# A hybrid decoder step with 32 experts: norms applied behind the projections, router work between jobs, and a reordered start of the first expert

**Profile.** The page is one execution under the profiler, slowest core; times in us unless marked ns, Lnnn a source line. Parts: engine busy times, 40 slices in busy tenths (PEclk is TensorE's granted clock), DMA queues, the critical chain, the costliest instruction groups (busy, mean ns, idle before and its releaser), DMA issues.

```text
span 1894.0 us, 26814 instructions
## 1 busy us (share of the span) xinstructions
PE 1691.2 (89%) x9731; PEld 962.5 (51%) x9732; DVE 731.9 (39%) x1760; ACT 363.6 (19%) x991; POOL 132.9 (7%) x164
## 2 busy tenths in 40 slices
PE   5998998899999998894899999999898989889995
PEld 3765887688877576663333333333333333333332
DVE  2555587777543311506232222222322222232223
ACT  1332435545232001301000101101101010110102
POOL 2000122112211000006000000000000000000000
PEclk8996999999999998995799999999999999999997
DMA  7773655463233532581599999999999999999992
GB/s 164 153 126 56 67 106 97 76 102 108 85 111 134 169 134 90 198 314 39 218 417 416 419 416 419 416 418 418 416 419 416 419 416 418 418 417 419 417 417 116
DMA packets 146217, 501.81 MB, mean 265 GB/s; under 512 B 10641, under 2 KB 72498, under 8 KB 113216
## 3 DMA queue, kind: packets, MB, share of 16 engines
q1 hardware_dynamic: 138432, 482.37, 70.4%
q0 software_dynamic: 2704, 9.70, 1.7%
q10 hardware_dynamic: 5011, 8.79, 1.5%
HBM read 492.25 MB, written 9.43 MB: 265 GB/s over the span
## 4 chain that ended last, share of the span: by engine, by line
PE 23%; DMA 12%; SPq 10%; DVE 4%; issue 1%; ACT 1%; DVEq 0%
DMA ring<-in_moe_w 12%; PE bank L1046 11%; PE bank L1062 8%; SPq L1189 6%; SPq L1192 5%; DVE arena L1782 1%; DVE arena L1780 1%; DVE arena L1778 1%; DVE arena L1779 1%; PE bank L1053 1%; PE bank L1087 1%; ACT arena L2271 1%; PE bank L1088 1%; PE bank L1038 0%; PE bank L1019 0%
## 5 line engine op out<-in xcount | busy, mean ns | idle before, releaser
L1046 PE MATMUL bank<-ring,arena 128*64 128x512 f32 x2048 | 473.1, 599 | 14.8 <-DMA ring<-in_moe_w 11.3
L1046 PEld LDWEIGHTS bank<-ring,arena 128*64 128x64 f32 x2048 | 138.4, 137 | 291.6 <-issue 214.6
L1062 PE MATMUL bank<-ring,arena 128*64 128x512 f32 x1024 | 249.5, 644 | 24.3 <-ACT arena L2271 24.3
L1827 DVE TENSOR_TENSOR xT<-xT,bank 128x288 f32<-128x288 f32 x256 | 98.9, 448 | 294.7 <-PE bank L1088 294.7
L603 PE MATMUL bank<-hT,ring 128*128 128x288 f32 x640 | 171.2, 410 | 1.4 <-ACT arena L2027 1.4
L1062 PEld LDWEIGHTS bank<-ring,arena 128*64 128x64 f32 x1024 | 78.2, 147 | 175.1 <-issue 172.2
L544 PE MATMUL bank<-hT,ring 128*128 128x288 f32 x512 | 136.1, 426 | 13.8 <-DVE hT L1331 13.8
L1823 DVE SCALAR_TENSOR_TENSOR arena<-bank,arena 128x512 bf16<-128x512 f32 x32 | 24.0, 750 | 294.3 <-ACT arena L2257 294.3
L603 PEld LDWEIGHTS bank<-hT,ring 128*128 128x128 f32 x640 | 116.5, 192 | 27.5 <-issue 1.7
L2263 ACT ACTIVATE arena<-arena 128x512 f32<-128x512 f32 x32 | 20.2, 630 | 573.8 <-DVE arena L1778 573.8
L544 PEld LDWEIGHTS bank<-hT,ring 128*128 128x128 f32 x512 | 100.2, 199 | 48.8 <-DVE hT L1331 14.3
(11 more groups left out here) (359 smaller groups left out, 1921.8 us busy)
## 6 DMA issues: line engine op xcount, KB each, us to landing
ring<-in_moe_w SPq DMA_DIRECT2D x384, 1024.0 KB, 20.9
ring<-in_w_in SPq DMA_DIRECT2D x32, 1024.0 KB, 10.4
ring<-in_xa_kv SPq DMA_DIRECT2D x8, 1024.0 KB, 5.5
ring<-in_cache_mem_k SPq DMA_DIRECT2D x8, 1024.0 KB, 4.9
ring<-in_cache_mem_v SPq DMA_DIRECT2D x8, 1024.0 KB, 5.0
ring<-in_state_gdn POOLq DMA_DIRECT2D x8, 512.0 KB, 6.0
out_state_s<-ring POOLq DMA_DIRECT2D x8, 512.0 KB, 4.2
ring<-in_conf_pw SPq DMA_DIRECT2D x4, 1024.0 KB, 5.1
```

Source lines behind the costliest of these rows:

```text
L1046: last = mm(half_of(1 + q // 2, q % 2), x[:, k, :], ring[:, w_slot(k), 512 * q:512 * (q + 1)], start=False, stop=(k == KC - 1), skip_group ...
L1062: last = mm(half_of(b, n), act_T[:, f % 4, CAP * (f // 4):CAP * (f // 4 + 1)], ring[:, w_slot(KC + i), o:o + 512], start=(f == 0), stop=(f ...
L1827: tt(xT[:, c, :], xT[:, c, :], bank[SCATTER[c % 4]][:, 0:T], ALU.add).then_inc(scat_add, 1)
```

**Starting point.**

| | us |
|---|---|
| median of 3 runs | 1897.12 |
| lowest and highest | 1894.86, 1907.26 |
| profiled execution | 1895.7 |
| its span, first to last instruction | 1894.0 |
| TensorE busy in the span | 1691.2 (89%) |
| VectorE busy | 731.9 (39%) |
| ScalarE busy | 363.6 (19%) |
| GpSimd busy | 132.9 (7%) |
| mean DMA rate over the span | 265 GB/s |
| bytes moved | 501.81 MB |

**Computes.**

```python
def block(x, ...):
    y, ... = mixer(rms_norm(x, norm_mix), ...)          # gated delta rule and a convolution branch, then w_out
    x = x + y
    x = x + cross_attn(rms_norm(x, norm_xa), mk, mv, xa_q, xa_o)   # 4 heads, 256 memory rows
    x = x + moe(rms_norm(x, norm_ffn), router_w, router_b, w1, b1, w2, b2)
    return x
y = rms_norm(x, norm_final)

def rms_norm(x, g, eps=1e-6):
    return x * rsqrt(mean(x * x, axis=-1) + eps) * g

def moe(h, ...):
    logits = h @ router_w + router_b                     # 32 experts
    top_v, top_i = top_k(logits, 4); gate = softmax(top_v)
    for e in range(32):
        hid = h @ w1[e] + b1[e]                          # 1024 -> 2048
        act = clamped_swiglu(hid)                        # 1024
        out += combine[:, e:e+1] * (act @ w2[e] + b2[e])
```

**Change tried.**

1. `residual` takes a gain. Behind each add it multiplies the chunk by the norm's gain alone into `hT` and signals `gained`. The next products wait chunk by chunk. For `xa_q` the reciprocal root is multiplied on as VectorE (before: ScalarE) copies the queries out of PSUM. The last two sums of squares lie behind `xa_q`'s first job.
2. For the router and the output the root is made per token as a row number: `token_sum` makes the sum of squares of each token on that token's partition, a [128, 3] tile `inv_norm` holds the roots, and it is applied as a scale in the copies of the transposed tokens, the logits and the output rows.
3. Router products and token sums lie between `xa_o`'s jobs, and two of six token transposes too. Each transpose has a bank of its own.
4. VectorE's router chain: zeros are written before the last projection; the running sum has a zero pad in front and needs no copies; slot numbers begin at 1, so that `place` needs no subtraction; many operations don't wait for themselves. The first list (`place`, one-hot) comes before the last three low parts, the round counts behind them, the gates behind the first gather.
5. Gate transposes and the eight output bias products lie in expert 0, behind its k steps 2, 4 and 7.
6. GpSimd's bias parts start after the last sample scores and work on up to 96 partitions at once.
7. At the end each add is followed by the gain; token sums and transposes of the first four chunks start while the rest is added. Rows of y leave in three transfers from two queues. ScalarE's tables for roots and exponentials are loaded ahead by a small activation.

```diff
-            def project(job, name, rhs, sums=False):
+            def project(job, name, rhs, after=None, gained_from=None):
...
+                        project_half(job + n, NP[name, p_], half, rhs, gained_from if n == 0 else None)
+                        if after is not None:
+                            after(n)
+            def token_sum(k, start):
+
+                pe.wait_ge(sq_made, sq[0] + 1)
+                for t in range(TT):
+                    last = mm(bank[6][0:TROWS[t], E * TT + t:E * TT + t + 1], SC[:, sq[0] % 2, tile_cols[t]], ones[:, 0:1],
+                              start=start and t == 0, stop=(k == KC - 1), skip_group_check=True)
+                last.then_inc(sq_used, 1)
...
-            project(J_OUT, "w_out", lambda k: gate_a[:, k, :], sums=True)
-            pe.wait_ge(norm_made, 4)
-            project(J_XQ, "xa_q", lambda k: hT[:, k, :])
...
+            project(J_OUT, "w_out", lambda k: gate_a[:, k, :], sums_beside_out)
+            project(J_XQ, "xa_q", lambda k: hT[:, k, :], sums_beside_xq, 0)
...
+            def router_chunk(k):
+
+                pe.wait_ge(gained, KC + k + 1)
+                for t in range(TT):
+                    mm(bank[6][0:TROWS[t], E * t:E * (t + 1)], hT[:, k, tile_cols[t]], w_router[:, k, :],
+                       start=(k == 0 and t == 0), stop=(k == KC - 1), skip_group_check=True)
+                token_sum(k, False)
+
+            def beside_xo(n):
+
+                if n >= 2:
+                    router_chunk(n - 2)
+                if n == 6:
+                    turn_rows(4, 0, 0, tok_turned)
+                    turn_rows(5, 1, 0, tok_turned)
+
+            project(J_XO, "xa_o", lambda k: xo[:, k, :], beside_xo)
+            router_chunk(KC - 2)
+            router_chunk(KC - 1)
+            turn_rows(0, 2, 0, tok_turned)
             for t in range(TT):
-                for hf in range(2):
-                    turn([(hT[:, 4 * hf + i, tile_cols[t]], P) for i in range(4)])
...
+                turn_rows(1 + t, t, 1, tok_turned)
...
+                    if first and k == 1:
+                        turn_gates()
+                    if first and k in (3, 6):
+                        for c in range(4):
+                            output_bias(4 * (k // 4) + c)
...
+                if first:
+                    pe.wait_ge(b2_added, KC)
                 turn_hot(e)
...
-            pe.wait_ge(rounds_made, 1)
-            pe.wait_ge(b2_added, KC)
-            pe.wait_ge(p_made, 1)
-            pe.wait_ge(b1_made, 1)
-            gather(hot_in, xg_done)
+            pe.wait_ge(p_made, 1)
+            gather(hot_in, xg_done, True)
+            pe.wait_ge(b1_made, 1)
+            pe.wait_ge(rounds_made, 1)
...
+            for c in range(4):
+                scatter(E - 1, c + 4)
+                token_sum(c, c == 0)
+            pe.wait_ge(gained, 2 * KC + 4)
             for t in range(TT):
...
+                turn_rows(t, t, 0, y_turned)
+            for c in range(4, KC):
+                token_sum(c, False)
+            pe.wait_ge(gained, 3 * KC)
+            for t in range(TT):
+                turn_rows(3 + t, t, 1, y_turned)
...
-            pool.wait_ge(proj_done, J_XO + 8)
+            pool.wait_ge(s_scores, NB)
...
+                    own(ts(hT[:, c, :], xT[:, c, :], vec(gain, c), None, ALU.mult), gained, wait=False)
+
+            def token_norms(n):
+
+                own(ts(inv_norm[:, 0:2], bank[6][:, E * TT:E * TT + 2], 1.0 / D, 1e-6, ALU.mult, ALU.add))
+                own(ts(inv_norm[0:NS, 2:3], bank[6][0:NS, E * TT + 2:E * TT + 3], 1.0 / D, 1e-6, ALU.mult, ALU.add), mean_in)
+                dve.wait_ge(mean_root, n)
+                own(V.reciprocal(inv_norm, inv_norm), inv_made)
...
+                own(tt(xq[:, c, :], proj_bank(j), SC[:, 2, :], ALU.mult), proj_free[j % 4], j // 4 + 1)
...
+            def running(a, b, c):
+
+                for n in range(RPAD.bit_length()):
+                    s = 1 << n
+                    own(tt(b[:, :, RPAD:], a[:, :, RPAD:], a[:, :, RPAD - s:RPAD + E - s], ALU.add))
+                    a, b, c = b, c, b
+                return a[:, :, RPAD:]
...
+            for g in range(3):
+                token_low(g)
+            dve.wait_ge(counts_done, 1)
...
+            own(one_hot(hot_in, slot_id, 0, CAP), p_made)
+            for g in range(3, 2 * TT):
+                token_low(g)
...
+            squares_of_rows(J_OUT)
+            take_root()
+            table(ACT.Exp)
...
+            table(ACT.Sqrt)
             squares_of_rows(J_XO)
+            token_root(1)
+            table(ACT.Exp)
```

302 lines of the change are left out of this document (157 added, 145 removed).

**Predicted.** Expert loop taken as a fixed-length weight stream at DMA rate, 31 x 30.1 = 933 us, so its start counts. 10.2 + 37.1 - 3.3 + 9.6 = 53.6 off 1895.7 gives 1842.1; median 1844, range 1834 to 1862.

**Outcome.** The kernel now needs 2.7% less time.

| us | before | after |
|---|---|---|
| median of 4 runs each | 1901.32 | 1848.91 |
| lowest and highest | 1894.86, 1907.26 | 1846.44, 1851.16 |
| profiled execution, span | 1895.7, 1894.0 | 1848.92, 1847.2 |

The ratio is 0.9725, with a 95% interval of 0.9684 to 0.9765. The forecast was 1844, with a range of 1834 to 1862. The table further up had three runs of the kernel before; the fourth, 1905.51, raises its median. Of the span, 46.8 us are gone where the sum had 53.6. I cut both traces at the same events. The numbers of before are those of the earlier trace rows and of its timeline.

What follows compares the result with a forecast made beforehand.

Steps and rivals of the forecast that it cites:

- place 2: From the xa_o projection's last job to SP's first issue for expert 1: 30.0 us instead of 67.1, saving 37.1 (29 to 41).
- place 3: First expert, lengthened by gate transposes and output bias products: ninth issue 24.3 us after the first, costing 3.3 (0 to 7).
- place 1: Norm in front of the query projection: no wait, idle time or lower clock, saving 10.2 us (8.5 to 11).
- place 4: Kernel's end, from the last expert's adds to the output: saves 9.6 us, 4 with transposes at lower clock, at most 11.
- The gap of 4.3: Before the first expert: 4.3 us in which TensorE reads its round counts and passes the skipped branch, kept whole.
- The marks: Forecast wrong if SP's first issue comes after 880 us, or the stream to the last expert's last piece lengthens over 4.
- The rules beside it: ScalarE's table load before the high parts (1.28 us by row, 2.66 by skill) and VectorE's port sharing; neither changes the sum.
- The rule of the port: GpSimd locks the port shared with VectorE for its whole instruction; a gain multiplication could be held 4.05 us, normally costing nothing.
- Small passes dear: Rival, chance 0.2: small products not at half price, or lower clock in router and end; 8 to 11 us less gain, 1854.
- Ring runs dry: Rival, chance 0.1: expert 0 waits for its adds or gates; weight stream stops 8 to 10 us more, 1853.
- same attention: Rival, chance 0.05: attention waits for cached keys, not queries, so the query projection's gain is worth nothing; 1854.
- slower: Rival, chance 0.03: the expert loop becomes bound by TensorE at the lower clock; 1910 at 8 us of it.

Runs made afterwards that it cites:

- experiment 2: Changed kernel, three parts undone one by one: GpSimd's bias work behind the last xa_o job (1853.54 us), query projection's wait back (1857.60), router behind projection (3.0 us lost).

**Right and wrong, step by step.**

**What bounds it** was right. Steady rate, 30.1 us an expert, a stream of fixed length that starts at SP's first issue: all of it is found again (30.1 us for 12 landed pieces from the fourth expert of the stream on), and each place's gain arrived at the end. The closeness of the sum is in part luck. It missed the span by 6.8 us: 4.3 are the unchanged head, 3.1 place 2, 2.4 place 3 and 0.5 place 1 and the attention, while 3.4 in and ahead of place 4 went the other way.

**Place 1** (10.2 forecast, 9.9 measured) was right in size and split. The run with the wait put back shows 3.1 idle and 3.3 clock for a wait of 3 us.

**Place 2** (37.1 forecast, 34.0 measured) was right in mechanism, with three terms mis-sized. From the end of the last job the sum had 7.7 for what chunks and transposes add. It is 10.7. A chunk costs 1.43 between jobs and not 1.0: halving the price of a router product was too bold. The pair 0.83 (router) and 0.67 (sums) of weight loads adds up to it. The last chunk falls to the lower clock, 2.4. The other way, I took the 1.04 of the earlier trace rows as the price of one row of transposes, but it was that of two (8 of them, each of two passes), which gave 1.2 back. Root to choice was 5.1 for 5.9, choice to round counts 7.65 for 7.9: these held within 15%, because no VectorE operation is held any more. The gap of 4.3 became 5.6. It had been carried over whole on the ground that the round counts come last in both. That was the step of this sum that failed: 1.5 us of register reads had lain beside the gather, and the gather is now done before them. The rest of the gap is the long branch.

**Place 3** (3.3 forecast, 5.7 measured): the first expert's part was right in size (ninth issue +23.4 for +24.3; the twelfth piece landed 2.8 us later than before, for 3.3). What the sum lacked is the two branches that the moved code made long: another 2.6 us of data by piece 36. With all of them short the stream is 3.4 us shorter. DMA didn't fall below 300 GB/s for 5 us; the lowest window read is 315 over 8 us.

**Place 4** (9.6 forecast, 11.6 measured): the doubled price of transposes again, some 1.5 us too much in each of two places, and a last transfer of 3.1 us behind the last copy where I had 4.5. Against it, the first transposes came 0.8 later behind the first add than I had counted, the token sums took 0.5 more and the copies 1.1.

**The unchanged head**: the last add behind w_out came at 717.90 instead of 713.60, with the same code. In the eleven other traces of this study without the 132 instructions at the head it came between 713.2 and 719.7. Eight traces, before and after among them, have the same number of instructions on every engine up to the first of these adds, and in them the last came at 713.2, 713.6, 715.0, 715.2, 715.4, 717.2, 717.3 and 717.9. A lower clock in some windows goes with it (from 360 to 420 us the mean is 0.97 in those from 717 on and 1.00 in those up to 716). It is a variation of about 5 us that no sum against one profiled execution can foresee. Without it the profiled execution of after would stand at 1844.6, where the sum had 1842.1.

**The marks.** Both that would have made the forecast wrong were hit: SP's first issue at 880.06 for "after 880", and the stream longer by 5.7 us for "over 4". Still the time is in the range. The first was put as a time of day and so took in the head's 4.3 us; as an interval (66.6 us from the first xa_o product) it would have asked what I wanted to know. The second did its work: it pointed at the branches.

**The rules beside it.** The table load is at 858.37 and lasts 1.28 us, and ScalarE's next activation starts at 859.66: no drain of the size that the Trainium skill (ScalarE: Activation LUTs) names is to be seen, and the sum stands. The rule of the port is borne out by experiment 2.

**The rivals.** "Small passes dear" was right for about a third: 3 us of the 8 to 11. "Ring runs dry", "same attention" and "slower" didn't come.

**What to carry to other kernels.**

Work that sits in a chain behind a wait is worth more than its length, because the wait costs TensorE's clock as well; put it between large products, not only earlier. When instructions are added or removed ahead of a branch, price the branch anew from the sequencer's records, and cut forecasts and traces by intervals between events of the same code, since an unchanged stretch can move by several us by itself. Judge a stream by the data that have landed, not by the issues: an earlier issue to a busy queue gains nothing. Before a step's price is taken from a grouped row, count how many passes the row holds.

**What the hardware showed unexpectedly.**

- A compare-and-branch of TensorE that jumps over about 361 instructions takes 0.32 to 0.49 us or 3.3 to 6.6, by where it stands modulo 256 instructions. In this program 230 to 70 (over 255) was short and 91 to 207 long, in 54 of 56 branches (four of each of 14 traces, each where it is first reached; several traces have them at the same places, and the loop's later ones took 0.21 to 0.23 at one and the same place). The exceptions are one at 51 with a jump of 401 and the one at 92. The Trainium skill (Advanced Engine Details and Errata, Control Flow Timing) gives about 108 ns for a compare-and-branch; the loop's own one took 0.08 to 0.25 us here, the skipping one never under 0.2. Why just these places are short, when a jump from 230 goes farther over block ends than one from 100, stays open.
- What a long branch waits for is a block of program: in all 33 it ended 1.2 to 1.5 us after the next 16 KB of q8 had landed. The 4.8 to 6.6 us beside the weights' stream against 3.3 to 3.9 without it are for the most part the later start of that load (2.4 to 4.2 us against 1.0 to 1.6).
- TensorE fell to 1.2 GHz while it was busy without a gap with products of 1 and 32 columns behind the large ones (12.00 of 12 us busy at a granted clock of 0.50).
- Fulfilled waits aren't free: two in one instruction, 0.106 us from one to the next, and 132 of them delayed the first product by 4.3 us.
